# A hybrid decoder layer on eight cores: two x loads of tile 1 wait for another weight chunk, and the hand-written orders around them are laid anew

## The chip, the cores and the metric

The kernel runs on one Trainium2 chip, on all 8 of its cores. Each core computes two of the sixteen sequences with its own copy of the weights, and the cores exchange nothing. The metric is the device time of the slowest core, in microseconds (us). TensorE (PE, with its weight loads as PEld), VectorE (DVE), ScalarE (ACT) and GpSimd (POOL) each run their own instruction stream in order. SyncE (SP) only issues transfers, also in order. The weights are loaded from POOL's queue, x and the output from SP's queue.

## The reference, cut to what matters

```python
ada = silu(c) @ w_ada + b_ada ; shift, scale, gate = split(ada, 3)
h = rms_norm(x, norm_g) * (1 + scale) + shift
z = h @ w_in            # -> xl | gl | q | k | v | ga, 512 columns each
y_lru = rg_lru(causal_conv(xl)) * silu(gl)
q, k = per-head rms_norm(q), per-head rms_norm(k)
y_att = moba_attention(q, k, v) * silu(ga)   # own block of 256, and the top 3 past blocks
out = x + gate * (concat(y_lru, y_att) @ w_out)
```

x is (16, 2048, 1024) float32, w_in is (1024, 3072), w_ada (1024, 3072), w_out (1024, 1024).

## The kernel before, in words

A core's 4096 rows are cut into 8 tiles of 512 rows (tile n, n = 0 to 7), and a tile into 4 units of 128 rows. Every engine has a list of steps, written out as a string of letters (`PE_ORDER`, `ACT_ORDER`, `DVE_ORDER`, `POOL_ORDER`, `SP_ORDER`, from L81 on). A letter names a row of steps in `rows` (L116), and takes the next step of that row. An engine works through its list strictly in order, and each step begins with its waits. A step is written here as kind, tile, index:

- `xl n.i`: ACT squares and sums the unit of x (L618), DVE scales the sum (L730), POOL takes the power -0.5 (L977). `xn n.i`: DVE writes the normalized unit (L735). `tr`: PE transposes it and DVE applies scale and shift (L747).
- `zk n.i`, `zq n.i`: key and query features; eight matmuls of 512 columns on PE (L435 or L447), a square on ACT (L627), a copy on DVE (L762). `ss n.j` sums the squares of the heads (PE L476, DVE L767, POOL L982 takes the power -0.5), `rx n.j` widens the result (POOL L987), and `bc n.j` brings it back through PE (L481) so that DVE can multiply (L785). Here j is 4 to 7 for the keys and 0 to 3 for the queries. `km n.j` sums keys on DVE (L792).
- `zv`, `zg`, `zx`, `zl`: values, attention gate, LRU input and LRU gate. `cv`, `gr`, `gi`, `sq`, `gx`, `s1` to `s3`, `a2` are the LRU.
- `qk H.g`, `pv H.g`: scores and weighted values of a head pair H; `tri` masks on POOL (L994), `fin` divides on DVE (L922, L925), `fy` gates on POOL (L1004). `ou B.x` is the output projection of a block (PE L576).
- `gate 0.x` computes the residual gate from w_ada's last third. It needs the load `wg` (POOL's queue, L1012) on PE and the bias load `gl 0.0` (SP's queue, L1086) on DVE. `wo` loads w_out (L1019).
- On SP, `xd n.i` loads a unit of x (L1034), `yd` and `ht` are transposing transfers (L1055, L1049), `rl` loads x for the residual (L1080), `st` stores.

The weights come in this order on POOL's queue: w_ada, the value chunk of w_in, the key chunk, then the query chunk (`ld_wi[2]`), the attention-gate chunk (`ld_wi[5]`), two small LRU tensors, the LRU input chunk (`ld_wi[0]`), the LRU gate chunk (`ld_wi[1]`). `ld_k[7]` counts the last eighth of the key chunk. The wait on it at L1040 stands before every `xd`, and only acts at the first one, `xd 1.0`.

PE's short results share three PSUM banks `W`. A step takes the next bank in PE's list, and `gw` (L338) makes it wait until ACT and DVE have read the step three places before it. The order of PE's list so decides also which reader PE waits for.

Of the kernel before, what the change touches and what calls it, by code (L numbers as in the profile page):

```python
# [70 lines left out]
def first_groups():  # L71
# [7 lines left out]
G0 = first_groups()  # L79

PE_ORDER = (  # L81
    "ttaddddccchhhcichihicihchiioeifpfooeeglgkekcbfplhrbrpigjodgdboobpfkclcphojhcokopilchdipocfphodhfpipolkgiepicqgoo"
    "hpqkgciqoohqlgppeifoopqjcqphpfookqpleeiocpjchdpookhpclqipophooicpcdioopphcpoofphdhdooipicpcphooiphkogpieipopmoof"
    "peooqppqpngoopqoolppqpkoolgpfeoopgpepoopcpoojpchcpkhoopfiloomppdhdoojipqlcnpcpookpqphoopqipooqhpcpoopicoohppfpoo"
    "pdpoopfhpioopcpoohpikipoopldioopmpgpoolpqpoonpqpqpoogpoopgpkoopepoopeoopqppqooqpfpoopgopqpojpompkoopepoopepoolpf"
    "poopjpoopnlopqooppcpookphpoopgpooipggppgooefooppcooppcphoopcpoophlhoppofpooikpqooppcpkoolpiqqphopfcoophjpoqkpool"
# [3 lines left out]
    "epmdklpoopqpoopnqpooepqpopoopmpoopfoppjooplpoopqpoopekooppgooppfooppqpoopnjoopqpkpooppoopqpoopoppoqopolpepoopgpo"  # L90
    "opopoppooppoopgpoopoppooppopoopqooppqpooppooppoopqqppssssssss")
ACT_ORDER = (
    "aaaannnnccccbbbababbbmdegegddfifhjdhmbjmeikaafgmfccmmehbijbagmbhjimbkacbmegmcegmhimfdjbfammfhjbkifmadmembgmaehmd"
    "ijdmmbgbcmhmbjimkmbbmcmmbmegcmcambmbmhfmmdmmaemdjgmmlfmmaimmhmjifmkedmmfmdmabmgbmbhmmemicmjcgmiblmbmmhjmmkmmbmma"
    "bmmemgmcmmegmmbmmhmimcmmfmimjmmlammmfmfhmmjmmaddmmkmmmemfammgmhmmmmddmmiemmgmmlmjimmbmmmhmjfmmfkfmmdfaemmbgmmbmm"
    "bmmmmiegmmhjmmbhijmmkmebmagmmhmiemabmcjdgcbacchjdmidmbmckmbmbaegcmmbhmmbcmmfjeigbdmabhjmckiemdamfmffgmmbiehamgdm"
    "dmmcjmhbijbmmkmbmbmmbcmaegmbbmmegmmbhmijdmchmifmcjalkfmmfmmeammgfdidmmmdmcmmbmmmebmhmlbbmcmmbgmmjmmhijmmkmmcbmme"
    "gmbmegmmbmmimmhjfmdmhcjmmimlmkmmdmmmmmemgmmimmmmdmmhmmjfmmemmglmmmmmmhjmmmmkmmdmmimmmmmmmmfmmfmmmmmmmmmmmmmm")
DVE_ORDER = (
    "bcbcbcbcazzzzffjggfghbfhgfghbfghfghjhlhcimnmonllickojkuilpfdugpwdqbwhrbjksccoukqddirufjsfgpgobfcuhpfghqqrfsrmgug"  # L100
    "bnsohujicjhkmlnhfovigkbupvkhfcgvqvkrblhsciuvfopqgvevelujhlrjsfgofgibufhvghpcuffqhrpfgsigqmungrbhohfgfhcjguskhhlt"
    "ujblicvvmkunvbocvpkeiupqejlriklsfuogffjqgrhbtigshopuvpjcffivguhvqvgrsiqfhfbugrmnsogiumhfgnhhohpcutkvvubvckpkubll"
    "vvcjqvjqrkbsuvojtrlulesocevufgkphkkqulpkrsimfngoffujqgrjgspmhnvoifbhuvcivpqgrfsgbqocvhrhpbfhcjguslohefgieljuhlub"
    "fgpcvuvhqfrfsvgumngoufjhqbuvgfrgchujskhmhfnglovbfihvucgpvqrvhsbilkujpkckoqfrgeusbvohjleculvipfgufivvgqhpjfqfhrgu"
    "fggrshbsfhmgufngomhfgnholuhhctkbivijcpukpqrksvbiiokcluvleelqvjujfgtfgvuhfrfgishigoufvgvhpvhqurpsfjqrgmshngfoumfg"
    "hnhohkpujltvivpquilrsvuotvulqrjkpsvuovuvvqurlpkusqrksuvuvvvxxxyxy")
POOL_ORDER = (
    "aaaabecbcbcabcbbccabcfdhgdhdbcfagaddhgbacbhcdggbcdbacgbcdbcghghabcdadbchdgbcgbchgdabcgdbcbcgbacdbcbcedgadhgahgdd"
    "bcgbcdhggabcdhbgcdbbcdcabgcbcdhdgaghgdagddggadbgchhddbcbggcbdhahcabcbcdgabcdgbchhddgabcgddgbcgdbgcadbcbcgdgbachh"
    "bcdgadbcaggdghdhgbcbcdbcbcbdgcbbdccagbchhdadggadbcdbgcgbcdgbchbhdcgbdbcgcbcdhghgddgddghdghgddggdggdgii")  # L110
SP_ORDER = (
    "faacaaaecceafbfccbaccdabedcaebacddbacebcceadebabcccdcecccadcdeabceaccbdcedcbabedecdbeccaadbabebcacdccaccedcadecc"
    "fbecdacbedbcbacbccedcaceabdaebdbdccecedcdgeccceccddceeccccdccdcecegcdddddd")


# [45 lines left out]
def build_program():  # L161
# [18 lines left out]
    def sig(name, by=1):  # L180
        return Sig(es.enter_context(nc.semaphore(name)), by)
# [90 lines left out]
    ld_wi = [sig("ld_wi%d" % i, 16) for i in range(6)]  # L272
    ld_k = [sig("ld_k%d" % i, 16) for i in range(8)]
# [47 lines left out]
    def wn(*st):  # L321
        return wnum.get(st, "none")
# [704 lines left out]
    def sp(e):  # L1027
        w = Waits(e)
        e.dma_start(out=PAR[:], in_=par_d[:, :]).then_inc(ld_par.sem, ld_par.tick(0))
        e.dma_start(out=CST, in_=con_d[:, :]).then_inc(ld_con.sem, ld_con.tick(0))  # L1030

        def load_x(n, u):
            q = ld_x[3 if (n, u) == (0, 3) else xslot(n, u)]
            e.dma_start(out=xa(n, u), in_=x_d[(n * 4 + u) * 128:(n * 4 + u + 1) * 128, :]).then_inc(q.sem, q.tick(("x", n, u)))  # L1034
        for u in range(4):
            load_x(0, u)
        for st in sp_plan:
            k, n, i = st
            if k == "xd":
                w.wait_ge(ld_k[7], 0)  # L1040
                w.wait_ge(d_hn, (0, i) if n == 1 and i < 3 else (n, i - 1) if n > 1 and i else (1, 0) if n == 1 else (n - 1, 3))
                load_x(n, i)
            elif k == "ht":
                w.wait_ge(d_hn, (n, i))
                for z in ("zq", "zk", "zx", "zl"):
                    w.wait_ge(p_w, wn(z, n - 2, 3))
                for z in ("zv", "zg"):
                    w.wait_ge(p_w, wn(z, n - 2, i))
                e.dma_start_transpose(out=HT[:, n % 2, :, i * 128:(i + 1) * 128], in_=HN[:, i % 2, :]) \  # L1049
                    .then_inc(ld_h[i].sem, ld_h[i].tick((n, i)))  # L1050
            elif k == "yd":
                B, hp = i // 4, i % 4
                w.wait_ge(g_y, i)
                w.wait_ge(p_w, wn("ou", B - 2, 3))
                e.dma_start_transpose(out=YA[:, B % 2, hp, :].rearrange("p (a q) -> p a q", a=2),  # L1055
                                      in_=Y[:, hp, :, :].rearrange("p a q -> p (a q)")).then_inc(ld_y[hp].sem, ld_y[hp].tick(B))
            elif k == "st":
                J = n * 2 + i
                w.wait_ge(d_ot, (n, i * 2 + 1))
                e.dma_start(out=out_d[J * 128:(J + 1) * 128, :], in_=X[:, 1 + i, :]).then_inc(st_out[i].sem, st_out[i].tick(n))  # L1060
            elif k == "se":
                J = 30 + i // 2
                if i % 2:
                    w.wait_ge(d_ot, (15, i))
                else:
                    w.wait_ge(g_ra, i)
                e.dma_start(out=out_d[J * 128:(J + 1) * 128, i % 2 * 512:(i % 2 + 1) * 512],
                            in_=resid(15, i // 2)[:, i % 2 * 512:(i % 2 + 1) * 512]).then_inc(st_out[i // 2].sem, st_out[i // 2].tick(15 + i % 2))
            elif k == "rl":
                J = n * 2 + i  # L1070
                if n == 15:
                    w.wait_ge(d_hn, (7, 3))
                    if i:
                        w.wait_ge(ld_h[2], (7, 2))
                        w.wait_ge(ld_h[3], (7, 3))
                elif n:
                    w.wait_ge(st_out[i], n - 1)
                else:
                    w.wait_ge(d_hn, (1, 1 + i))
                o = e.dma_start(out=resid(n, i), in_=x_d[J * 128:(J + 1) * 128, :])  # L1080
                if n == 15:
                    o.then_inc(ld_z[i].sem, ld_z[i].tick(0))
                else:
                    o.then_inc(ld_x[1 + i].sem, ld_x[1 + i].tick(("r", n, i)))
            elif i == 0:
                e.dma_start(out=GATE[0:NSEQ, :], in_=bass.AP(bg_d.tensor, 0, [[0, NSEQ], [1, D]])).then_inc(ld_gate.sem, ld_gate.tick(0))  # L1086
# [95 lines left out]
```

## Time and profile before

| what | value |
|---|---|
| median of 3 runs | 796.46 us (795.68 to 797.06) |
| profiled execution, time | 799.21 us |
| profiled execution, span of the slowest core (core 4) | 797.7 us |
| spans of the 8 cores | 790.1 to 797.7 us |
| PE busy | 722.6 us, 91% of the span |
| ACT, DVE, POOL busy | 555.7, 523.1, 358.0 us |
| share of PE in the chain that ended last | 77% |

All times within the execution count from the first instruction of core 4. The profiled execution took 2.75 us more than the median, and 1.5 us of its own time lie outside the span. Engines are named as in the profile; a line such as L447 is a line of the kernel before. The page gives busy time by engine and the chain of waits; the trace answers with instructions in order of time, with busy time in chosen stretches, and with the time from issue to landing of transfers.

### The profile page before, as it was taken

How to read it: one execution, taken by the hardware profiler on the slowest of the kernel's cores; microseconds unless marked ns; L12 is line 12 of the kernel's file. 1: busy time of each engine (PE TensorE's matmuls, PEld its weight loads, DVE VectorE, ACT ScalarE, POOL GpSimd, SP SyncE). 2: the span in 40 equal slices, each digit the busy share in tenths (PEclk: the TensorE clock that was granted, in tenths of full speed). 3: DMA queues.
4: the chain of work that ended last, by engine and by line, in shares of the span. 5: the costliest groups of instructions: out<-in, count | busy, mean ns of one | idle time of the engine just before them, and what ended most of it. 6: DMA issues, size and time to landing. Idle time of an engine off the chain costs nothing.

```text
span 797.7 us, 20029 instructions; the slowest of 8 cores (790.1 to 797.7 us)
## 1 busy us (share of the span) xinstructions
PE 722.6 (91%) x6551; PEld 379.4 (48%) x6656; DVE 523.1 (66%) x1122; ACT 555.7 (70%) x737; POOL 358.0 (45%) x361
## 2 busy tenths in 40 slices
PE   0377999999999999999999999999999999999886
PEld 0333444444554555555555545444554555555443
DVE  0113787977777877756468868778878568844334
ACT  2132478666878778788899775667787678878871
POOL 9007257545663364421315667535762365312122
PEclk9997899999999999999999999999999999999998
DMA  8999868152345211254301531663033305011124
GB/s 163 180 175 177 131 120 199 47 149 44 98 103 142 62 62 58 71 148 122 97 6 26 142 90 49 186 149 80 28 98 106 90 32 120 32 33 60 35 67 163
DMA packets 68572, 78.56 MB, mean 98 GB/s; under 512 B 46068, under 2 KB 52340, under 8 KB 68472
## 3 DMA queue, kind: packets, MB, share of 16 engines
q1 hardware_dynamic: 58472, 62.07, 28.4%
q0 software_dynamic: 10000, 15.21, 13.0%
q8 instruction: 57, 0.93, 0.5%
q14 instruction: 43, 0.35, 0.1%
HBM read 65.19 MB, written 16.79 MB: 103 GB/s over the span
## 4 chain that ended last, share of the span: by engine, by line
PE 77%; DMA 7%; ACT 5%; issue 5%; DVE 3%; POOL 3%; SPq 0%; DVEq 0%; ACTq 0%; POOLq 0%
PE W L447 24%; PE W L576 12%; PE W L470 11%; PE OB L563 8%; PE S L536 8%; DMA WI<-w_in 4%; PE S L542 4%; ACT PT L696 3%; PE W L481 2%; DMA YA<-Y 2%; PE W L489 2%; PE W L494 1%; POOL RSC L982 1%; PE W L460 1%; PE W L435 1%
## 5 line engine op out<-in xcount | busy, mean ns | idle before, releaser
L696 ACT ACTIVATE PT<-S 128x1024 bf16<-128x1024 f32 x224 | 222.6, 1022 | 39.2 <-PE OB L563 18.9
L447 PE MATMUL W<-HT,WI 128*128 128x512 bf16 x945 | 230.1, 387 | 5.1 <-DVE SM L767 0.8
L994 POOL TENSOR_TENSOR PT<-PT,CB 128x512 bf16<-128x512 bf16 x64 | 78.7, 1229 | 217.2 <-ACT PT L692 217.2
L982 POOL TENSOR_TENSOR RSC<-SM 128x8 bf16<-128x8 f32 x64 | 114.8, 1794 | 94.2 <-DVE SM L767 89.1
L447 PEld LDWEIGHTS W<-HT,WI 128*128 128x128 bf16 x992 | 92.8, 99 | 104.1 <-issue 19.3
L563 PEld LDWEIGHTS OB<-KV,PT 128*128 128x128 bf16 x2176 | 91.3, 98 | 56.1 <-issue 32.1
L563 PE MATMUL OB<-KV,PT 128*128 128x65 bf16 x2176 | 110.6, 194 | 4.4 <-ACT PT L696 3.7
L470 PE MATMUL W<-WI,HT 128*128 128x512 bf16 x461 | 112.1, 386 | 1.4 <-issue 0.5
L536 PE MATMUL S<-QR,KV 64*128 64x256 bf16 (+1 forms) x1152 | 103.0, 267 | 5.8 <-ACT PT L696 4.3
L762 DVE COPY TMP<-W 128x512 f32<-128x512 f32 x64 | 43.9, 689 | 45.8 <-ACT SQ L627 43.5
L627 ACT ACTIVATE SQ<-W 128x512 bf16<-128x512 f32 x64 | 38.0, 597 | 45.2 <-PE W L447 33.2
L470 PEld LDWEIGHTS W<-WI,HT 128*128 128x128 bf16 x480 | 44.6, 99 | 49.6 <-issue 6.2
L542 PE MATMUL S<-UNST,CB 64*128 64x512 bf16 x352 | 67.0, 376 | 0.0
L536 PEld LDWEIGHTS S<-QR,KV 64*128 64x128 bf16 x1152 | 42.4, 94 | 48.8 <-issue 33.1
L640 ACT ACTIVATE TMP<-W 128x512 f32<-128x512 f32 x64 | 38.0, 597 | 36.8 <-PE W L470 17.0
L576 PE MATMUL W<-WO,YL 128*128 128x512 bf16 x223 | 58.5, 380 | 4.5 <-issue 1.7
L576 PE MATMUL W<-WO,YA 128*128 128x512 bf16 x237 | 61.5, 381 | 0.2
L998 POOL TENSOR_TENSOR LR<-LR 128x512 f32<-128x512 f32 x32 | 35.2, 1101 | 58.7 <-ACT LR L672 58.7
L692 ACT ACTIVATE PT<-S 128x768 bf16<-128x768 f32 x64 | 51.9, 810 | 13.3 <-PE S L536 9.1
L936 DVE TENSOR_TENSOR X<-OT,X 128x512 f32<-128x512 f32 x60 | 44.7, 745 | 12.1 <-DVE OT L933 5.7
L933 DVE TENSOR_TENSOR OT<-W,GATE 128x512 f32<-128x512 f32 x60 | 41.2, 687 | 16.7 <-PE W L576 15.6
L1004 POOL TENSOR_TENSOR Y<-FO,GA 128x256 bf16<-128x256 f32 x64 | 46.1, 723 | 13.1 <-DVE FO L925 12.4
(129 smaller groups left out, 1013.7 us busy)
## 6 DMA issues: line engine op xcount, KB each, us to landing
X<-x SPq DMA_DIRECT2D x62, 512.0 KB, 4.5
out<-X SPq DMA_DIRECT2D x30, 512.0 KB, 3.2
KV<-w_ada POOLq DMA_DIRECT2D x8, 512.0 KB, 24.0
WI<-w_in POOLq DMA_DIRECT2D x4, 1024.0 KB, 58.1
WI<-w_in POOLq DMA_DIRECT2D x16, 128.0 KB, 35.7
KV<-w_ada POOLq DMA_DIRECT2D x2, 1024.0 KB, 14.1
WO<-w_out POOLq DMA_DIRECT2D x1, 2048.0 KB, 23.1
YA<-Y SPq DMA_TRANSPOSE x64, 3.3
```

The source lines that it names most:

```text
L447: o = e.matmul(wb(st)[:, :], WI[:, kt, ft * 128:(ft + 1) * 128], HT[:, n % 2, kt, :], start=(kt == 0), stop=(kt == 7))
L470: o = e.matmul(wb(st)[:, :], HT[:, n % 2, kt, i * 128:(i + 1) * 128], WI[:, kt, c * 512:(c + 1) * 512], start=(kt == 0), stop=(kt == 7))
L536: o = e.matmul(S[g % 2][:, hl * 512 + c0:hl * 512 + c0 + 256 - q0], kk[r, :], q[r, q0:256], start=(slot == 0), stop=(slot == 1 and not mas ...
L542: o = e.matmul(S[g % 2][:, hl * 512:(hl + 1) * 512], bcast(CB[r:r + 64, c:c + 1], [[0, 128]]), bcast(UNST[r:r + 64, B % 2, :], [[0, 2], [1 ...
L563: o = e.matmul(OB[:, (qt * 2 + hl) * 65:(qt * 2 + hl + 1) * 65], PT[:, g % 2, c0:c0 + 128], VR[:, t, (hp * 2 + hl) * 65:(hp * 2 + hl + 1) ...
L576: o = e.matmul(wb(st)[:, :], lhs, WO[:, kt, nh * 512:(nh + 1) * 512], start=(kt == 0), stop=(kt == 7))
L692: e.activation(PT[:, g % 2, :].rearrange("p (a n) -> p a n", a=2)[:, :, 0:384], S[g % 2][:, :].rearrange("p (a n) -> p a n", a=2)[:, :, 0: ...
L696: e.activation(PT[:, g % 2, :], S[g % 2][:, :], AF.Exp).then_inc(a_ex.sem, a_ex.tick(g))
L936: e.tensor_tensor(xr, OT[:], xr, ALU.add).then_inc(d_ot.sem, d_ot.tick((B, i)))
L982: e.tensor_tensor(RSC[:, c:c + 8], sm(S_SSQS + c, S_SSQS + c + 8), bcast(sm(S_NHALF), [[0, 8]]), ALU.pow).then_inc(g_rsc.sem, g_rsc.tick(( ...
L994: e.tensor_tensor(p, p, bcast(TRI, [[0, 2], [0, 2], [1, 128]]), ALU.mult).then_inc(g_tri.sem, g_tri.tick(H))
L1004: e.tensor_tensor(Y[:, hp, :, :], FO[:, H % 2, :].rearrange("p (q d) -> p q d", q=2), GA[:, (B % 2) * 2:(B % 2) * 2 + 2, hp * 128:(hp + 1) ...
```

## The change

The wait ahead of the first `xd` is on the query chunk in place of the key chunk. The orders of all five engines are laid anew up to about step 117 of PE's list (tile 1, block 0). After that point the lists are the same as before. No instruction is added or removed.

```diff
@@ sp(e), step "xd"
-                w.wait_ge(ld_k[7], 0)
+                w.wait_ge(ld_wi[2], 0)
```

The letters, cut to the lines that change:

```diff
 PE_ORDER = (
-    "ttaddddccchhhcichihicihchiioeifpfooeeglgkekcbfplhrbrpigjodgdboobpfkclcphojhcokopilchdipocfphodhfpipolkgiepicqgoo"
-    "hpqkgciqoohqlgppeifoopqjcqphpfookqpleeiocpjchdpookhpclqipophooicpcdioopphcpoofphdhdooipicpcphooiphkogpieipopmoof"
+    "ttaddddccchhhciihcihcchihieoififeegolpgkekcbflophrbrgidopjgdboopbfkclchpoojhcpkilchdioocphpfdoohfppiklgiepicqhpg"
+    "oogqkciqoohqlgppeifoopqjcqphpfookqpleeiocpjchdpookhpclqipophooicpcdioopphcpoofphdhdooipicpcphooiphkogpieipopmoof"
 ACT_ORDER = (
-    "aaaannnnccccbbbababbbmdegegddfifhjdhmbjmeikaafgmfccmmehbijbagmbhjimbkacbmegmcegmhimfdjbfammfhjbkifmadmembgmaehmd"
+    "aaaannnnccccbbbbbababdmegegddfimfhdjhbjeikmafacmfgcmehmbjibamgbhjimbkcbmegmacegmhimfjdbafmmfhjbkifmadmembgmaehmd"
 DVE_ORDER = (
-    "bcbcbcbcazzzzffjggfghbfhgfghbfghfghjhlhcimnmonllickojkuilpfdugpwdqbwhrbjksccoukqddirufjsfgpgobfcuhpfghqqrfsrmgug"
-    "bnsohujicjhkmlnhfovigkbupvkhfcgvqvkrblhsciuvfopqgvevelujhlrjsfgofgibufhvghpcuffqhrpfgsigqmungrbhohfgfhcjguskhhlt"
+    "bcbcbbccjazzzzffgjgfhgfhhfggbfighfighlbhiihmncomllnkokujclfdpjpguwdwqhbkrbuscckodduqrfgfsbgpojfcuhpfghqqrfgsrmug"
+    "bnsohuchkjplhmfngvjoibikuvkhfcgvqvkrblhsciuvfopqgvevelujhlrjsfgofgibufhvghpcuffqhrpfgsigqmungrbhohfgfhcjguskhhlt"
 POOL_ORDER = (
-    "aaaabecbcbcabcbbccabcfdhgdhdbcfagaddhgbacbhcdggbcdbacgbcdbcghghabcdadbchdgbcgbchgdabcgdbcbcgbacdbcbcedgadhgahgdd"
+    "aaaabcbcbcbcbcbacebcdfaghdhbcdgadadghbgacbhcfdgbcbdabcgcdbcghghabcdadbchdgbcgbchgdabcgdbcbcgbacdbcbcedgadhgahgdd"
 SP_ORDER = (
-    "faacaaaecceafbfccbaccdabedcaebacddbacebcceadebabcccdcecccadcdeabceaccbdcedcbabedecdbeccaadbabebcacdccaccedcadecc"
+    "aacaafcaefcfcaacbcbecdabedcaebacddbacebcceadebabcccdcecccadcdeabceaccbdcedcbabedecdbeccaadbabebcacdccaccedcadecc"
```

Read as steps, these are the stretches that the prediction speaks of:

```
PE   before  zk0.0 zk0.1 zk0.2 ss0.4 ss0.5 ss0.6 zk0.3 bc0.4 zq0.0 ss0.7 bc0.5 ss0.0 bc0.6 zq0.1 bc0.7 ss0.1 zq0.2 ss0.2
             bc0.0 bc0.1 qk0.0 zg0.0 bc0.2 zx0.0 pv0.0 zx0.1 qk1.1 qk2.2 zg0.1 zg0.2 zl0.0 gi0.0 ...
PE   after   zk0.0 zk0.1 zk0.2 ss0.4 ss0.5 ss0.6 zk0.3 bc0.4 bc0.5 ss0.7 zq0.0 bc0.6 ss0.0 zq0.1 zq0.2 ss0.1 bc0.7 ss0.2
             bc0.0 zg0.0 qk0.0 bc0.1 zx0.0 bc0.2 zx0.1 zg0.1 zg0.2 zl0.0 qk1.1 gi0.0 pv0.0 ...
ACT  before  zk0.2 xl1.0 zk0.3 xl1.1 zq0.0 zq0.1 zq0.2 qk0.0 zg0.0
ACT  after   zk0.2 zk0.3 zq0.0 xl1.0 zq0.1 xl1.1 zq0.2 zg0.0 qk0.0
DVE  before  zk0.0 zk0.1 zx0.0 ss0.4 ss0.5 zk0.2 ss0.6 bc0.4 xl1.0 zk0.3 bc0.5 ss0.7 zq0.0 ss0.0 bc0.6 xl1.1 zq0.1 ss0.1 bc0.7 zq0.2
DVE  after   zk0.0 zk0.1 ss0.4 zx0.1 ss0.5 zk0.2 bc0.4 ss0.6 zk0.3 bc0.5 bc0.6 zq0.0 ss0.7 ss0.0 xl1.0 zq0.1 km0.4 ss0.1 bc0.7 zq0.2
POOL before  ss0.6 rx0.6 xl1.0 ss0.7 rx0.7 ss0.0 ss0.1 rx0.0 rx0.1 xl1.1 ss0.2 rx0.2 wg tri0.0 a20.0 fy0.0 ... ss0.3 rx0.3 wo ...
POOL after   ss0.6 rx0.6 ss0.7 rx0.7 ss0.0 rx0.0 ss0.1 xl1.0 rx0.1 ones ss0.2 rx0.2 tri0.0 wg xl1.1 fy0.0 ... a20.3 rx1.5 wo ...
SP   before  gl0.0 xd1.0 xd1.1 yd0.0 xd1.2 xd1.3 xd2.0 rl0.0 yd0.1 yd0.2 rl0.1 xd2.1 gl0.1 ht2.0 gl0.2 yd0.3 yd0.4 ht2.1 xd2.2
SP   after   xd1.0 xd1.1 yd0.0 xd1.2 xd1.3 gl0.0 yd0.1 xd2.0 rl0.0 gl0.1 yd0.2 gl0.2 yd0.3 xd2.1 xd2.2 yd0.4 ht2.0 yd0.5 ht2.1 rl0.1
```

Further on, ACT before has `sq0.1 xl2.1 zv1.2 zq1.0 qk6.8 zx1.0 cv1.0 qk6.9`, and after `sq0.1 zv1.2 zq1.0 qk6.8 zx1.0 cv1.0 qk6.9 xl2.1`. PE before has `tr1.0 zx0.2 pv1.1 gi0.1 ss0.3 gate0.0`, after `tr1.0 zx0.2 gi0.1 qk2.2 pv1.1 ss0.3 gate0.0`.

## Rows read from the trace of the kernel before

**Rows 1.** The page: busy time by engine with its share of the span, and the chain's shares.
```profile
PE 722.6 (91%) x6551; PEld 379.4 (48%) x6656; DVE 523.1 (66%) x1122; ACT 555.7 (70%) x737; POOL 358.0 (45%) x361
PE 77%; DMA 7%; ACT 5%; issue 5%; DVE 3%; POOL 3%; SPq 0%; DVEq 0%; ACTq 0%; POOLq 0%
```

**Rows 2.** Stretches of core 4: width; busy PE, PEld, DVE, ACT, POOL; clock; DMA share; GB/s.
```profile
70.00:80.00 10.00, 7.01 (x44) 3.23 (x44) 4.28 (x11) 1.19 (x2) 7.11 (x8) 0.83 1.14 163
80.00:90.00 10.00, 9.88 (x53) 4.53 (x54) 5.71 (x11) 4.12 (x7) 3.95 (x5) 0.83 0.89 130
```

**Rows 3.** Issues by POOL and SP; then transfers: KB, us from issue to landing.
```profile
14.32 2.10 POOL L966 DMA_DIRECT2D WI<-w_in  x2
...
17.15 2.13 POOL L966 DMA_DIRECT2D WI<-w_in  x2
...
52.25 1.16 SPq L1034 DMA_DIRECT2D X<-x  x2
...
X<-x SPq DMA_DIRECT2D x1, 512.0 KB, 8.8
...
WI<-w_in POOLq DMA_DIRECT2D x1, 1024.0 KB, 48.7
...
WI<-w_in POOLq DMA_DIRECT2D x1, 1024.0 KB, 54.2
...
WI<-w_in POOLq DMA_DIRECT2D x1, 1024.0 KB, 62.0
```

**Rows 4.** PE in order of time, 61 to 92 us: start, length, line, operands, idle before.
```profile
61.03 3.58 PE L435 MATMUL W<-HT,WI 128*128 128x512 bf16 x8
64.83 2.79 PE L447 MATMUL W<-HT,WI 128*128 128x512 bf16 x8
...
70.54 3.12 PE L447 MATMUL W<-HT,WI 128*128 128x512 bf16 x7 [0.22 <-DVE SM L767]
...
79.95 3.30 PE L470 MATMUL W<-WI,HT 128*128 128x512 bf16 x8
...
91.23 2.15 PE L447 MATMUL W<-HT,WI 128*128 128x512 bf16 x7
```

**Rows 5.** DVE and POOL in order of time, the same stretch.
```profile
65.22 0.75 DVE L785 SCALAR_TENSOR_TENSOR KV<-TMP,SM,W 128x512 bf16<-128x512 f32 x1 [3.78 <-PE W L481]
68.72 0.16 DVE L767 TENSOR_SCALAR SM<-W 128x8 f32<-128x8 f32 x1
...
64.01 1.63 POOL L982 TENSOR_TENSOR RSC<-SM 128x8 bf16<-128x8 f32 x1
...
70.86 0.61 POOL L987 COPY RSXH<-RSC 128x512 bf16<-128x512 bf16 x1 [0.19 <-POOL RSC L982]
```

**Rows 6.** PE and ACT in order of time, 100 to 146 us.
```profile
103.33 0.24 PE L476 MATMUL W<-CB,SQ 128*128 128x2 bf16 x4 [0.62 <-DVE HT L747]
...
137.42 1.89 PE L447 MATMUL W<-HT,WI 128*128 128x512 bf16 x8 [0.84 <-ACT KV L635]
...
135.64 1.06 ACT L618 ACTIVATE HN<-X 128x1024 bf16<-128x1024 f32 x1 [0.45 <-DMA X<-x]
```

**Rows 7.** Gate and w_out: landings, and the PE steps that read them.
```profile
KV<-w_ada POOLq DMA_DIRECT2D x2, 1024.0 KB, 14.1
WO<-w_out POOLq DMA_DIRECT2D x1, 2048.0 KB, 23.1
...
103.56 1.89 PE L499 MATMUL W<-KV,SMB 128*2 128x512 bf16 x8
...
152.66 1.02 PE L576 MATMUL W<-WO,YL 128*128 128x512 bf16 x4 [0.22 <-issue]
```

**Rows 8.** The gate's first step on DVE; SP's issues before it; one x landing.
```profile
104.56 0.69 DVE L871 TENSOR_SCALAR GATE<-GATE 2x1024 f32<-2x1024 f32 x1
...
101.24 13.97 SPq L1034 DMA_DIRECT2D X<-x  x3
...
X<-x SPq DMA_DIRECT2D x1, 512.0 KB, 5.3
```

## The prediction

> **What bounds the kernel now.** I read the page first: PE is busy 91% of the span and holds 77% of the chain that ended last [rows 1]. The time can change only where PE idles or runs at the lower clock, for no instruction is added or removed. Next come the stretches. From 70 to 80 us PE is busy 7.01 of 10 us, at a mean clock of 0.83. From 80 us on it is full (9.88 of 10) [rows 2]. So the start-up up to 80 us is where an order can still win something; behind it PE runs through a fixed list, and whatever lead it has at 155 us, where the lists become the same, it carries to the end.
>
> Then the transfers, to see whether the start-up waits for weights. The first x load of tile 1 was issued at 52.25, when the last key piece had landed, and landed 8.8 us later, at 61.05 [rows 3]. The query chunk was issued at 14.3 and took 48.7: it landed at 63.0. The attention-gate chunk, the second of that pair of issues: 15.2 + 54.2 = 69.4. The LRU input chunk: 17.2 + 62.0 = 79.2 [rows 3]. PE's first query step starts at 64.83, 1.8 us after its chunk, and the first attention-gate step at 79.95, 10.5 us after its own [rows 4]. **No weight is what PE waits for between 57 and 80 us**; it waits for the ladder of square, sum, POOL's power, and bc. One rung on POOL costs 1.63 + 0.19 + 0.61 = 2.43 us [rows 5], and there are seven before attention can begin.
>
> **Part 1, the wait.** Between 52.2 and 63.0 us the queues brought 2 MB of query weights (float32 in memory) and 1 MB of x, 3.6 us per MB; the next 2 MB took from 63.0 to 69.4, 3.2 per MB. With x out of the way the query chunk lands at 52.2 + 6.4 to 7.2, about 59. The x loads then share the engines with the attention-gate chunk, land at 59 + 8.8 = about 68, and that chunk lands at 69.4 as before, since the same bytes are in by then. Gain by itself: nothing, as PE can't start `zq 0.0` before 65. Cost: x is 7 us later. On ACT `xl 1.0` is now queued behind the square of `zq 0.0`, which below ends at 71.0, so x has 3 us of slack. If it came later than that, the square of `zq 0.1` behind it would wait, and PE's `ss 0.1` with it, one for one. I take zero; the bounds are 0 and +2.
>
> **Part 2, the ladder.** The head is unchanged up to `zk 0.3`: 61.03 to 64.6, eight matmuls in 3.58 us, which is the 1.2 GHz level [rows 4] (at 2.4 GHz a step shows 1.89 us [rows 6], and the next starts some 0.15 before its end). `bc 0.4` ends at 65.04 as before and DVE multiplies from 65.22 to 65.97 [rows 5]. Now DVE has `ss 0.6` behind that multiply, so POOL's power for it starts at 66.2, not at 64.01 [rows 5]: **2.2 us lost**. `bc 0.5` needs the bank of `ss 0.6`: 66.2. `ss 0.7` waits for the copy of `zk 0.3` (66.8). `zq 0.0` starts at 67.0 against 64.83 [rows 4], and still at the lower clock, since PE has idled more: it ends at 70.3. DVE has `ss 0.7` behind `bc 0.6` and the copy of `zq 0.0`, so at 72.1 against 68.72 [rows 5]; PE idles from 70.6 to 72.3.
>
> From here the new order earns it back. `zq 0.1` starts at 72.4 (before 70.54), but `zq 0.2` follows it without a stop at 74.1, where `bc 0.7` and `ss 0.1` stood between them before. POOL meanwhile does `ss 0.7` to `rx 0.0` in two rungs, 72.3 to 77.2. DVE reads `zq 0.2` by 77.9, `ss 0.2` and `bc 0.0` follow, and `zg 0.0` starts at 78.4 against 79.95 [rows 4]. Then `zg 0.0`, `qk 0.0`, `bc 0.1`, `zx 0.0` (81.0, chunk there at 79.2), `bc 0.2` (POOL's last rung ends at 82.5), `zx 0.1`, `zg 0.1`, `zg 0.2` stand back to back, and `zl 0.0` starts at 88.0. Before it started at 91.23 [rows 4], with 0.6 us of qk and pv done first that now come later. Lead at the upper clock throughout: 91.2 - 0.6 - 88.0 = 2.6 us.
>
> The clock is the open term. Before, PE fell to 1.2 GHz after its stops at 68 to 70 and at 77 to 80 us: the steps at 70.54 and 79.95 took 3.12 and 3.30 us [rows 4]. Each such step costs 3.3 - 1.9 = 1.4 us. The new order has stops at 70.6 and 76.4. With no slowed step the lead is 2.6, with one 1.2, with two -0.2. I take one, for two stops of the same length as before can cost at most two steps, and the new ones are a little shorter: **lead 1.2 us**, bounds -1.6 (three slowed) and +2.6.
>
> **Part 3, after 100 us.** PE stopped 0.62 us for DVE before `ss 0.3` and 0.84 us for ACT's copy of `zv 1.2` [rows 6]. The first is now filled by `gi 0.1`, `qk 2.2` and `pv 1.1`. The second came from `xl 2.1`, a square that itself waited 0.45 us for x and held `zv 1.2` back by 1.06 us more [rows 6]; it now comes six steps later, though there it can delay `zv 1.3`. Of 1.46 us I count **1.0**; bounds 0 and 1.5.
>
> **Part 4, transfers moved.** `wg` now follows `tri 0.0` on POOL, which follows the last rung at 82.5: issued at about 84. With 14.1 us to landing [rows 7] and a second issue behind the first it is there at about 99, and the x loads of tile 1 may by then share the engines with it and make it 1 or 2 us later. PE's gate step ran at 103.56 [rows 7], and with the lead at 101.5: hidden, or short by some tenths. `wo` moves from between `rx 0.3` and `xl 1.2`, near 107, to behind `rx 1.5`, near 133. It took 23.1 us beside several x loads; `wg`, of the same size in two halves, took 14.1 for each [rows 7]. So it lands between 148 and 156, against `ou 0.0` at 152.66 less the lead of 2.2 [rows 7]. The traffic of the new stretch is one x load and two transposes, so I take 150.5, just hidden. For both together I charge **0.3 us**; bounds 0 and 4.
>
> **The sum** against the profiled execution: -1.2 - 1.0 + 0.3 = -1.9 us, so 797.3 where it was 799.21. That execution lies 2.75 above the median; the same step on the median gives 796.46 - 1.9 = **794.6 us**.
>
> **The rivals.** First, *nothing to be seen*: the two slowed steps return, the part after 100 us gives its 1.0 and the transfers take some of that: 0 to -1.3, about 796.0. For it speaks that each rung is set by POOL's 2.43 us, which no order shortens.
>
> Second, *slower by DVE's order*: `ss 0.6` and `ss 0.7` sit behind multiplies that wait for PE, and PE waits for their banks. If PE idles long enough to run `zq 0.1`, `zq 0.2` and `zg 0.0` all at 1.2 GHz, the three cost 4.2 us, and the lead of 2.6 becomes -1.6. If Part 3 then gives nothing and the transfers take their 0.3, that is +1.9: 798.4 us. The change turns slower, Part 3 counted in, once `zl 0.0` starts after 90.6 + 1.0 - 0.3 = 91.3.
>
> Third, *slower by w_out*: if `wo` takes its old 23.1 us, it lands at 155.9 and holds `ou 0.0` and PE's whole list for 155.9 - 150.5 = 5.4 us; less the lead of 2.2 that is +3.2: 799.7. It decides as soon as the landing passes 152.7.
>
> Fourth, *the gate's bias*. Two x loads issued at 101.24 took up to 5.3 us [rows 8]. `gl 0.0` is now issued right behind those two; DVE read it at 104.56 [rows 8]. Issued at 102.3, it is in time if its 8 KB overtake the x loads and need under 2.3 us. If it lands with them, at 101.9 + 5.3 = 107.2, DVE stands 2.7 us, of which PE sees about 1 at `zl 0.2`, whose bank waits for the gate's read: 795.6. The Trainium skill, DMA: Bandwidth & Descriptors, Queues, rings and completion order, says that each DMA engine consumes the descriptors of a ring in order, which speaks for the later landing; no row before shows a small load behind a large one.
>
> Fifth, the change may do more than I trace: DVE's sums of keys move into its stops, and less waits behind them after 85 us. That would be -4, 792.5.
>
> **How the numbers follow.** Forecast (faster by 0.9 to 3.2 us, centre 1.9) 0.45; nothing to be seen 0.24; DVE's order 0.12; w_out 0.10; the bias 0.04; more gain 0.05. A measurement of this kernel can tell about 0.2%, 1.6 us, from no change. Of the forecast's 0.45 some 0.37 lies past that bound and 0.08 within; with the larger gain faster is 0.42. Slower is 0.10 of DVE's order and w_out's 0.10. The same is 0.08 + 0.24 + 0.02 + 0.04 = 0.38. The range reaches from 791.5 (past the forecast's best, inside the larger gain's tail) to 799.3 (DVE's order whole, and w_out except its worst); it leaves out about 0.15.
>
> **What would show it.** In the changed profile: SP's first x issue near 59 and x landed by 69; ACT's first square of tile 1 at about 71; `zq 0.0` at 67, `zq 0.2` directly behind `zq 0.1`; `zg 0.0` at 78.4 to 79.6; POOL's power for `ss 0.6` at 66.2; no stop of PE at `ou 0.0`; the gate's first step on DVE without a wait for a transfer. It is wrong if PE runs at the lower clock after 80 us for longer than before, or if w_out lands after 151.

## The result, and the profile after

The kernel after takes 801.2 us (median of 7 runs), the kernel before 797.06 in the same runs: a ratio of 1.0056, with an interval of 1.0040 to 1.0072. **It is slower by 0.56%, 4.5 us on the median of before.** I had forecast 794.6, a gain of 1.9 us; the sign is wrong, and the time lies outside the range. Some executions of every kernel run several per cent longer, with the cores of one half of the chip at a lower clock; they are left out of all ratios and averages here.

The page of after: its head, busy time by engine, and the chain's shares.
```profile
span 798.7 us, 20131 instructions; the slowest of 8 cores (791.0 to 798.7 us)
...
PE 728.0 (91%) x6656; PEld 377.3 (47%) x6656; DVE 523.4 (66%) x1122; ACT 556.0 (70%) x737; POOL 360.4 (45%) x361
...
PE 76%; DMA 7%; ACT 4%; DVE 4%; issue 4%; POOL 3%; SPq 0%; DVEq 0%; ACTq 0%; POOLq 0%
```

Beside [rows 1] nothing here tells of a loss: the same share of PE, and a chain alike within a point. The slowest core is now core 2. The loss has to be looked for by stretches. PE of core 2: width, busy time, clock, DMA share, GB/s; below it, core 2 of before.
```profile
70.00:80.00 10.00, 6.53 (x48) 1.00 1.15 171
80.00:90.00 10.00, 10.00 (x57) 0.98 0.69 103
...
100.00:120.00 20.00, 16.57 (x107) 0.91 0.24 73
...
160.00:200.00 40.00, 37.72 (x249) 0.96 0.33 96
```
```profile
100.00:120.00 20.00, 19.18 (x134) 1.00 0.72 140
160.00:200.00 40.00, 39.04 (x279) 1.00 0.39 96
```

The start-up looks as hoped. From 70 to 80 us PE is busy 6.53 us at full clock, where it was busy 7.01 at 0.83 [rows 2]. The losses come behind it: 3.4 us idle from 100 to 120 us, at a clock of 0.91, where before idles 0.8 us at 1.00, and 2.3 us idle from 160 to 200 us, where before idles 1.0. PE of core 2 in order of time (start, length, line, operands, idle before and what ended it) shows both parts.
```profile
65.62 0.59 PE L481 MATMUL W<-CB,RSXH 128*128 128x128 bf16 x4 [1.27 <-DVE SM L767]
...
66.35 3.31 PE L447 MATMUL W<-HT,WI 128*128 128x512 bf16 x8
...
71.67 0.24 PE L476 MATMUL W<-CB,SQ 128*128 128x2 bf16 x4 [1.78 <-DVE SM L767]
71.78 3.61 PE L447 MATMUL W<-HT,WI 128*128 128x512 bf16 x16
...
77.65 0.24 PE L476 MATMUL W<-CB,SQ 128*128 128x2 bf16 x4 [1.80 <-DVE TMP L762]
...
78.00 1.89 PE L470 MATMUL W<-WI,HT 128*128 128x512 bf16 x8
...
87.48 1.97 PE L447 MATMUL W<-HT,WI 128*128 128x512 bf16 x8
...
100.18 1.89 PE L499 MATMUL W<-KV,SMB 128*2 128x512 bf16 x8 [0.27 <-DMA KV<-w_ada]
...
107.62 3.16 PE L447 MATMUL W<-HT,WI 128*128 128x512 bf16 x8 [3.19 <-DVE GATE L875]
...
130.28 0.38 PE L481 MATMUL W<-CB,RSXH 128*128 128x128 bf16 x4 [0.59 <-POOL RSXH L987]
...
140.27 1.89 PE L470 MATMUL W<-WI,HT 128*128 128x512 bf16 x8 [0.60 <-DVE SM L767]
...
146.84 0.59 PE L494 MATMUL W<-LR,WBD 128*128 128x512 bf16 x2 [1.40 <-DVE LR L840]
...
153.55 1.02 PE L576 MATMUL W<-WO,YL 128*128 128x512 bf16 x4
...
163.97 2.74 PE L447 MATMUL W<-HT,WI 128*128 128x512 bf16 x8 [2.19 <-DVE YL L811]
```

`zq 0.1` and `zq 0.2` stand back to back at the upper clock (sixteen matmuls in 3.61 us, where before seven took 3.12 [rows 4]); `zg 0.0` is at 78.00, `zl 0.0` at 87.48. Then two new long stops. `zl 0.2` waits 3.19 us for the gate's bias step on DVE, and then runs at 1.2 GHz (3.16 us against 1.89). `zq 1.2` waits 2.19 us for DVE's read of `zl 1.2`. `ou 0.0` at 153.55 has no stop: w_out was in time.

DVE of core 2 in order of time shows where the first stop comes from.
```profile
104.94 1.68 DVE L871 TENSOR_SCALAR GATE<-GATE 2x1024 f32<-2x1024 f32 x1 [3.25 <-DMA GATE<-bg]
106.80 0.68 DVE L875 SCALAR_TENSOR_TENSOR GATE<-W,GATE 2x512 f32<-2x512 f32 x1 [0.17 <-DVE GATE L871]
```

And SP of core 2, issues in order of time:
```profile
58.12 0.90 SPq L1034 DMA_DIRECT2D X<-x  x2
...
97.43 0.99 SPq L1034 DMA_DIRECT2D X<-x  x2
98.48 0.57 SPq L1086 DMA_DIRECT2D GATE<-bg  x1
```

The 8 KB of the bias were issued at 98.48, behind two x loads, and DVE got them at 104.94, 6.5 us later. In before DVE took them at 104.56 with no wait [rows 8].

To compare kernels I measure on each core between four fixed steps of PE's list: its first key step `zk 0.0`, the first gate step, `ou 0.0` and `ou 0.2`. Medians of the eight cores of one profiled execution, and the sum on the slowest, in us. E13, an experiment further below, has the same lists and the same wait as before over these stretches; it was profiled on its own:

| | `zk 0.0` to gate | gate to `ou 0.0` | `ou 0.0` to `ou 0.2` | sum, largest of a core |
|---|---|---|---|---|
| before | 50.74 | 48.81 | 10.03 | 111.4 (core 6) |
| after | 47.83 | 49.81 | 12.36 | 115.5 (core 2) |
| after less before | -2.91 | +1.00 | +2.33 | +4.2 |
| E13 | 48.34 | 48.75 | 10.02 | 109.3 (core 5) |

**Between the profiled executions of before and after the median core loses about 0.4 us up to `ou 0.2` (-2.91 + 1.00 + 2.33), and the slowest core 4.2.** The second and third columns can be relied on: before and E13 agree in them within 0.1 us. The first can't be read from one execution. The same start-up took 50.74 us in before, 50.14 in E7, 49.66 in E6 (its bias load alone moved) and 48.34 in E13; the new start-up took 47.69 to 48.41 in the eleven executions that have its orders (all of them medians of eight cores). By the averages of these medians the gain is 1.6 us and not 2.9. The granted clock from 60 to 100 us varies with it: 0.78 to 0.91 on the cores of before, 0.83 to 0.96 on those of E13.

Nor is 0.4 us what a typical core loses. Over all executions the eight cores' spans average 795.0 us in after (7 executions) and 792.7 in before (27, recorded with E1), and the slowest core's 799.1 and 795.5: **the average core loses 2.3 us, the slowest 3.6**, and the metric is the slowest core.

### The profile page after: what moved, and what is told of

Read it like the earlier page. It is cut to its first block, busy times and chain, and to the rows that moved or that the text cites. A ratio compares the mean times of both kernels' runs of the same rounds, so it can differ in the third digit from the quotient of the medians.

```text
span 798.7 us, 20131 instructions; the slowest of 8 cores (791.0 to 798.7 us)
## 1 busy us (share of the span) xinstructions
PE 728.0 (91%) x6656; PEld 377.3 (47%) x6656; DVE 523.4 (66%) x1122; ACT 556.0 (70%) x737; POOL 360.4 (45%) x361
## 4 chain that ended last, share of the span: by engine, by line
PE 76%; DMA 7%; ACT 4%; DVE 4%; issue 4%; POOL 3%; SPq 0%; DVEq 0%; ACTq 0%; POOLq 0%
PE W L447 23%; PE W L576 12%; PE W L470 10%; PE OB L563 8%; PE S L536 8%; PE S L542 4%; DMA KV<-w_ada 4%; ACT PT L696 2%; PE W L481 2%; PE W L494 2%; PE W L489 2%; POOL RSC L982 1%; PE W L460 1%; PE W L435 1%; DMA YA<-Y 1%
## 5 line engine op out<-in xcount | busy, mean ns | idle before, releaser
L447 PE MATMUL W<-HT,WI 128*128 128x512 bf16 x992 | 236.9, 384 | 5.5 <-DVE GATE L875 3.2
L982 POOL TENSOR_TENSOR RSC<-SM 128x8 bf16<-128x8 f32 x64 | 114.7, 1793 | 101.5 <-DVE SM L767 96.4
L576 PE MATMUL W<-WO,YL 128*128 128x512 bf16 x240 | 62.2, 382 | 2.3 <-DMA YA<-Y 1.2
```

The source lines that it names most:

```text
L447: o = e.matmul(wb(st)[:, :], WI[:, kt, ft * 128:(ft + 1) * 128], HT[:, n % 2, kt, :], start=(kt == 0), stop=(kt == 7))
L576: o = e.matmul(wb(st)[:, :], lhs, WO[:, kt, nh * 512:(nh + 1) * 512], start=(kt == 0), stop=(kt == 7))
L982: e.tensor_tensor(RSC[:, c:c + 8], sm(S_SSQS + c, S_SSQS + c + 8), bcast(sm(S_NHALF), [[0, 8]]), ALU.pow).then_inc(g_rsc.sem, g_rsc.tick(( ...
```

## The experiments

My theory after the result: the start-up gain of 2.9 us is real, and two new waits behind it take it back, the late bias (E2) and the bank of `zl 1.2` (E1). The rival: the new orders as a whole, or the new wait of the x loads, carry the loss.

### E1: the bank alone (after, `zl 1.2` put back behind `ou 0.1` on PE)

```diff
- PE  zl1.1 qk8.12 qk8.13 zl1.2 ou0.1 gr1.1 zq1.2
+ PE  zl1.1 qk8.12 qk8.13 ou0.1 gr1.1 zl1.2 zq1.2
```

> The changed kernel with one PE step put back: zl 1.2 stands behind ou 0.1 and gr 1.1 again, as in the kernel before. Theory A (two stops added by the new orders: PE's zq 1.2 waits 2.19 us for DVE's zl 1.2 on every core, and the gate's bias lands late): the stretch from ou 0.0 to ou 0.2 falls from 12.36 to 10.0 us on every core, the median by about 2.3 us, the ratio to the kernel before from 1.0056 to about 1.0027. Theory B (the later x loads are the cause): no change, 1.0056, as PE would wait somewhere else for the same thing. Theory C (the time is lost to the clock or to the spread between cores): the stretch shrinks, but the slowest core doesn't move.

Measured: 1.0037 (1.0022 to 1.0053). `ou 0.0` to `ou 0.2` falls from 12.36 (the median) to 10.96 us on all cores, not to 10.0. PE of E1's slowest core keeps a smaller stop:
```profile
159.56 3.61 PE L447 MATMUL W<-HT,WI 128*128 128x512 bf16 x16 [0.78 <-DVE YL L811]
```

PE's short results share three banks, and a step waits for the reader of the step three places before. In after that is, for `zq 1.2`, the step `zl 1.2`, and DVE reads `zl 1.2` only behind its work on `ou 0.1`. In E1 it is, for `zl 1.2`, the step `zl 1.1`, since `ss 1.1` has moved ahead of that one; and on DVE the sums `km 1.4` and `km 1.5`, 0.67 us each, both stand between `ou 0.0` and the read of `zl 1.1`, where before has `km 1.5` alone. In before the step three places ahead of `zl 1.2` is `ss 1.1`, long read. E9, below, takes this place from before on PE and on DVE, and needs 10.02 us: PE's order is the cause of 1.4 us (E1), and the two orders together of the rest; which of them makes the last 0.9 was not tried.

### E2 and E3: the bias alone, and both

```diff
- SP  xd1.0 xd1.1 yd0.0 xd1.2 xd1.3 gl0.0 yd0.1
+ SP  gl0.0 xd1.0 xd1.1 yd0.0 xd1.2 xd1.3 yd0.1
```

> The changed kernel with one SP step put back: the bias load of the gate, gl 0.0, is issued first again. Theory A: DVE's first gate step no longer waits for a transfer, the stretch from the gate step to ou 0.0 falls from 49.8 (53.4 on the worst core) to about 48.8 us on all cores, the slowest core gains most: 1 to 3 us, ratio about 1.003 to 1.004. Theory B: at most 0.3 us, since the x loads and all else are as late as before.

> Both steps put back. Theory A: both stops go, and the 2 to 3 us won in the start-up stay: faster than the kernel before by 1 to 2.5 us, ratio 0.997 to 0.999. Theory B: still slower than before. If one stop only hid the other, the gain of both is less than the sum of the two single ones.

Measured: E2 1.0024 (1.0012 to 1.0036), E3 1.0012 (1.0002 to 1.0022). With the bias first, gate to `ou 0.0` is 48.84 us on every core where after had 49.63 to 53.37 (one core, that saw no stop, 48.84). The bias costs 0.32%, the bank 0.19%, both 0.44% of the 0.56% (differences of the ratios; E2's interval lies apart from that of after, E1's overlaps it, so the bank's share needs E7 beside it). What is left, 0.12%, is at the edge of what these runs can tell, but no start-up gain shows either: the cores' average span in E3 is 793.5 us, against 792.7 in before.

### E6 and E7: the same two edits put into before

```diff
- SP  gl0.0 xd1.0 xd1.1 yd0.0 xd1.2 xd1.3 xd2.0
+ SP  xd1.0 xd1.1 yd0.0 xd1.2 xd1.3 gl0.0 xd2.0
```

> The kernel before with one SP step moved: the bias load gl 0.0 behind xd 1.3, where the changed kernel has it. Theory A: DVE's first gate step, at 104.6 us before, waits until the bias lands behind the two x loads, at 106 to 107.5; PE loses 0 to 2 us, ratio 1.000 to 1.0025. Theory B: no effect, the bias lands in time as it is small.

```diff
- PE  pv7.11 ou0.1 gr1.1 zl1.2 zq1.2
+ PE  pv7.11 zl1.2 ou0.1 gr1.1 zq1.2
```

> The kernel before with one PE step moved: zl 1.2 ahead of ou 0.1 and gr 1.1, as the changed kernel has it. Theory A: the stretch from ou 0.0 to ou 0.2 grows from 10.03 to about 11.4 us on every core (the 1.4 us that putting it back gave in the changed kernel), ratio about 1.0018. Theory B: no effect.

Measured: E6 1.0039 (1.0027 to 1.0051), E7 1.0060 (1.0041 to 1.0079). In E6 gate to `ou 0.0` takes 51.54 us (50.70 to 53.60 by core), 2.7 more than in before. First DVE, then PE of E6's core 1:
```profile
107.58 0.68 DVE L871 TENSOR_SCALAR GATE<-GATE 2x1024 f32<-2x1024 f32 x1 [3.92 <-DMA GATE<-bg]
```
```profile
109.37 0.38 PE L481 MATMUL W<-CB,RSXH 128*128 128x128 bf16 x4 [2.27 <-DVE GATE L875]
```

In E7 `ou 0.0` to `ou 0.2` takes 13.59 us (12.39 to 14.03 by core), 3.6 more. Its slowest core, PE:
```profile
162.13 2.64 PE L447 MATMUL W<-HT,WI 128*128 128x512 bf16 x7 [2.22 <-DVE YL L811]
...
165.42 1.36 PE L576 MATMUL W<-WO,YL 128*128 128x512 bf16 x4
```

The stop is 2.2 us as in after, and the steps behind it run partly at 1.2 GHz. Each edit alone makes before slower by as much as the whole change did, or nearly: causes, then, and not companions.

### E4 and E5: the wait for the query chunk

```diff
-                w.wait_ge(ld_k[7], 0)
+                w.wait_ge(ld_wi[2], 0)
```

> The kernel before with the new wait alone: its first xd waits for the query chunk, all orders as before. ACT then has xl 1.0 ahead of the square of zk 0.3 while x lands at about 68 us, not 61. Theory A: the new wait is harmless only with the new ACT order; here PE's zk 0.3 square, and the ladder behind it, is late by 3 to 5 us, slower by up to that. Theory B says slower too, and that the changed kernel suffers from the same; what tells them apart is whether ACT waits for x here and not in the changed kernel.

> The changed kernel, all its orders kept, with the wait put back to the key chunk: x of tile 1 arrives 6 us earlier, the query chunk up to 4 us later. Theory A (the new wait itself does nothing once ACT's order allows for it): the same as the changed kernel within 0.1%, ratio 1.0045 to 1.0067; from PE's first key step to the gate step 47 to 49 us as before the edit. Theory B (the later x loads cost): faster than the changed kernel by over 0.2%. If the wait gives something, it is slower.

E4 is before with this line alone; E5 is after with the line undone. Measured: E4 1.0068 (1.0055 to 1.0081), E5 1.0056 (1.0027 to 1.0085). In E4 `zk 0.0` to gate takes 56.20 us, 5.5 more than in before. ACT of E4's core 1:
```profile
69.53 1.06 ACT L618 ACTIVATE HN<-X 128x1024 bf16<-128x1024 f32 x1 [11.07 <-DMA X<-x]
...
73.24 1.06 ACT L618 ACTIVATE HN<-X 128x1024 bf16<-128x1024 f32 x1 [2.08 <-DMA X<-x]
```

Before's list has ACT square the x unit ahead of `zk 0.3`, so with x late ACT stands 11 us, and PE behind it. After's list has it behind `zq 0.0`, and there neither a cost nor a gain of the wait shows: E5 has the same ratio as after, if with an interval of 0.3% to either side, and 48.16 us to the gate against 47.83. So the later x loads aren't what makes after slow. The wait costs 5 us without the new ACT order, and with it is worth nothing that these runs can tell.

### E8 to E11: keeping the new start, and the orders of before behind it

Each engine's list begins as in after and goes on as in before from a step where both have done the same work; the bias goes first. The cuts of E8 are early (PE's step 68, `zk 1.0`), those of E9 late (PE 102, ACT 83, DVE 118, POOL 56, SP 20), so that only the end around `ou 0.0` is before's:

```diff
- PE  zq1.1 ou0.0 ss1.1 pv7.11 zl1.1 qk8.12 qk8.13 zl1.2 ou0.1 gr1.1 zq1.2
+ PE  zq1.1 ou0.0 zl1.1 qk8.12 qk8.13 ss1.1 pv7.11 ou0.1 gr1.1 zl1.2 zq1.2
- DVE ou0.0 zx1.2 cv1.1 km1.4 xl2.2 km1.5 zl1.1 fin0.7 ou0.1 zl1.2
+ DVE cv1.1 ou0.0 km1.5 ss1.1 zl1.1 xl2.2 fin0.7 gi1.0 ou0.1 zl1.2
```

> The changed kernel's orders up to about 120 us (PE up to zk 1.0) with the new wait, and the orders of the kernel before from there on; the bias load first. Theory A: it keeps the start-up's gain (gate step 47.8 to 48.2 us after the first key step, where the kernel before needs 49 to 52), and loses nothing behind it (gate step to ou 0.0 48.8, ou 0.0 to ou 0.2 10.03): faster than the kernel before by 1 to 2.5 us, ratio 0.997 to 0.999. Theory B: slower than the kernel before, as the changed kernel is.

> The changed kernel's orders until shortly before ou 0.0 (PE up to gi 1.0, DVE up to fin 0.6), the kernel before's from there on PE, ACT and DVE, and the bias load first. Against both steps put back, this also moves DVE's two key sums behind zl 1.1 and zl 1.2's reader. Theory A: the stop of 0.78 us ahead of zl 1.2 goes, ou 0.0 to ou 0.2 takes 10.03 us, not 10.96; the start-up's gain stays: 0.999 to 1.000 of the kernel before. If a new stop arises at the seam, 1.001 or above.

Measured: E8 1.0058 (1.0039 to 1.0077), E9 1.0012 (1.0000 to 1.0023). E8 keeps the start (48.22 us) and loses 2.9 us between the gate step and `ou 0.0`, most of it in a stop of 0.84 to 2.60 us just behind the place where its lists are joined. PE of its core 3:
```profile
130.03 0.38 PE L494 MATMUL W<-LR,WBD 128*128 128x512 bf16 x1 [2.52 <-DVE LR L840]
```

E9 has the start (48.11), the middle (48.86) and the end (10.02) as good as either kernel, 2.6 us ahead of before's profiled execution in sum (and level with E13's, 107.1), and is still no faster. PE of its slowest core, 1, tells why:
```profile
174.31 1.86 PE L576 MATMUL W<-WO,YL 128*128 128x512 bf16 x4 [3.18 <-DMA YA<-Y]
175.96 1.91 PE L576 MATMUL W<-WO,YA 128*128 128x512 bf16 x4
```
SP of the same core:
```profile
159.38 0.51 SPq L1060 DMA_DIRECT2D out<-X  x1
162.99 0.33 SPq L1034 DMA_DIRECT2D X<-x  x1
163.37 1.22 SPq L1049 DMA_TRANSPOSE HT<-HN  x1
164.68 0.51 SPq L1080 DMA_DIRECT2D X<-x  x1
166.53 0.34 SPq L1060 DMA_DIRECT2D out<-X  x1
166.96 1.69 SPq L1055 DMA_TRANSPOSE YA<-Y  x1
```

`ou 1.0` waits for the transposed block `yd 0.7`. POOL had its input done at 160.1, but SP issues it at 166.96, since it stands behind `xd 2.3`, `ht 2.2`, `rl 1.0` and `st 0.1`, and those wait for inputs of their own. **A PE that comes earlier only waits longer there**: the stop is 0.97 to 3.18 us on seven cores of E9, and 0.16 to 0.84 on seven cores of before. After has it too (2.71 us on its core 5).

E10 puts `wo` back where before has it; E11 gives SP before's order from its tenth step on.

```diff
E10
- POOL ss0.3 rx0.3 tri2.2 ... a20.3 rx1.5 wo0.0 tri5.7
+ POOL ss0.3 rx0.3 wo0.0 tri2.2 ... a20.3 rx1.5 tri5.7
E11
- SP  gl0.0 xd1.0 xd1.1 yd0.0 xd1.2 xd1.3 yd0.1 xd2.0 rl0.0 gl0.1 yd0.2 gl0.2 yd0.3 xd2.1 xd2.2
+ SP  gl0.0 xd1.0 xd1.1 yd0.0 xd1.2 xd1.3 yd0.1 xd2.0 rl0.0 yd0.2 rl0.1 xd2.1 gl0.1 ht2.0 gl0.2
```

> The kernel of e9 with the w_out load back at its old place on POOL's queue, behind rx 0.3. If the late w_out load crowds the transposes between 135 and 165 us and so costs later (PE waits 1.0 us for a transposed block near 174 us), this is faster than e9 by up to 1 us. If w_out is harmless where the change has it, the same within 0.1%, or slower, as it then shares the engines with the x loads.

> The kernel of e9 with SP's order of the kernel before from its tenth step on (yd 0.4 and ht 2.0 no longer behind xd 2.2). If the wait for a transposed block near 174 us comes from SP's order, it falls from 1.0 to 0.7 us or below and the kernel is faster by 0.3 to 1 us than e9; otherwise the same.

Measured: E10 1.0026 (1.0013 to 1.0039), E11 1.0067 (1.0047 to 1.0086). The early `wo` is no better (49.45 us from the gate to `ou 0.0`). With E11's SP order w_out does come late. PE of E11's core 3:
```profile
154.83 1.87 PE L576 MATMUL W<-WO,YL 128*128 128x512 bf16 x4 [4.64 <-DMA WO<-w_out]
```
Its transfer (KB, us from issue to landing), from the DMA view of the same core:
```profile
WO<-w_out POOLq DMA_DIRECT2D x1, 2048.0 KB, 23.9
```
In after, from the page:
```profile
WO<-w_out POOLq DMA_DIRECT2D x1, 2048.0 KB, 17.0
```

So my third rival names a real danger, which after escapes by its own SP order: 17.0 us, landed at 150.7, where I had 150.5.

### E12 to E14: `yd 0.7` issued as soon as it can be

```diff
- SP  st0.0 xd2.3 ht2.2 rl1.0 st0.1 yd0.7 xd3.0
+ SP  st0.0 yd0.7 xd2.3 ht2.2 rl1.0 st0.1 xd3.0
```

E12 is E9 with this, E13 before with it, E14 E3 with it.

> The kernel of e9 with one SP step moved: the transposing transfer yd 0.7 right behind st 0.0, so ahead of xd 2.3, ht 2.2, rl 1.0 and st 0.1. In e9 POOL had written its input at 160.1 us, SP issued it at 167.0 behind waits for DVE, it landed 7.2 us later, and PE's ou 1.0 waited 3.2 us for it and then ran at half clock. Theory A2 (the start-up's gain is given back at this block): the wait near 174 us is gone on all cores, and the kernel is faster than the kernel before, 0.997 to 0.999. Rival: the lead is lost at other places too, then the wait moves on and the ratio stays at 1.000 to 1.001.

> The kernel before with the same SP step moved. There PE waits only 0.2 to 0.7 us at ou 1.0. Theory A2: faster by at most 0.7 us, ratio 0.999 to 1.000, so less than in e12.

> The changed kernel with zl 1.2 and the bias load put back (e3), and yd 0.7 moved as in e12. Theory A2: it drops below e3's 1.0012 by 0.1 to 0.2%, to 0.999 to 1.000; against e12 it keeps the stop of 0.78 us ahead of zl 1.2, so it is 0.1% slower than e12.

Measured: **E12 0.9979 (0.9968 to 0.9990)**, E13 0.9987 (0.9973 to 1.0000), E14 1.0012 (1.0000 to 1.0023). In E12 the issue is 6.6 us earlier, and the stop is gone on all eight cores. SP and PE of its core 1:
```profile
160.36 1.18 SPq L1055 DMA_TRANSPOSE YA<-Y  x1
```
```profile
171.21 1.02 PE L576 MATMUL W<-WO,YL 128*128 128x512 bf16 x4
172.07 1.03 PE L576 MATMUL W<-WO,YA 128*128 128x512 bf16 x4
```

`ou 0.2` to `ou 1.0` falls from 12.90 us in E9 to 11.14, and the median from 797.87 to 795.14 us. E12 is faster than both kernels. Of its 0.21% the transfer alone, without the new start, gives 0.13% (E13, whose interval touches 1, and whose stop at `ou 1.0` is gone on all cores too). E12 against E13, run side by side, is what the new wait and the new lists up to `ou 0.0` are worth once that stop is out of the way: the times average 795.1 and 796.2 us, the cores' spans 791.0 and 792.0. **That is about 1 us**, clear of the noise in the cores' average (each is known to some 0.3 us), not in the ratios, whose intervals overlap. E14 misses what I expected. In its profiled execution the stop at `ou 1.0` is gone on all cores and only the 0.78 us before `zl 1.2` remain, yet its timed runs are no faster than E3's. Why is open, and it keeps the worth of this transfer from being settled.

## Why the prediction was wrong, point by point

**Parts 1 and 2, the start-up: right in direction, and about right in size.** I had a lead of 1.2 us, and some 2.1 at the gate step (101.5 for 103.56), where the stop before `ss 0.3` is gone. The two profiled executions show 2.91 there, but the same lists of before vary by 2.4 us from one execution to the next; the averages of the executions give 1.6, E12 against E13 about 1. Core 2 of after has `zq 0.0` at 66.35 (67.0 forecast), `zg 0.0` at 78.00 (78.4), `zl 0.0` at 87.48 (88.0), POOL's power for `ss 0.6` at 65.51 (66.2), ACT's first x square of tile 1 at 70.26 (about 71), SP's first x issue at 58.12 (59); `zk 0.0` itself is some 0.7 us earlier on this core than on core 4 of before. The stops I named are there, 1.78 and 1.80 us. I charged one slowed step behind them. `zg 0.0` took 1.89 us on six cores of after and 2.80 and 3.19 on the others, where all eight cores of before took 3.14 to 3.47, and those of E6, E7 and E13, with the same start, 2.97 to 3.56: this is the step that the new order saves.

The wait at zero: right, as far as E5's interval tells; and E4 shows the condition, which I had named (its cost when ACT's square comes before its x): 5.5 us.

**Part 3 is one of the two steps that failed**: "Of 1.46 us I count 1.0; bounds 0 and 1.5". I listed the stops that go, and for no stop asked what comes at the same place; the lower bound 0 excludes a loss for no reason. The 0.62 us before `ss 0.3` did go, which is part of the lead at the gate step. The 0.84 for `zv 1.2` went as well, but from the gate to `ou 0.0` E2, with the bias in time, takes 48.84 us and before 48.81. Core 2 of before, PE in order of time, the stops for other engines behind the gate step:
```profile
128.59 0.38 PE L481 MATMUL W<-CB,RSXH 128*128 128x128 bf16 x4 [0.50 <-POOL RSXH L987]
...
136.24 1.89 PE L447 MATMUL W<-HT,WI 128*128 128x512 bf16 x8 [0.71 <-ACT KV L635]
139.06 0.40 PE L536 MATMUL S<-QR,KV 64*128 64x256 bf16 x4 [0.67 <-ACT PT L696]
144.80 0.38 PE L494 MATMUL W<-LR,WBD 128*128 128x512 bf16 x1 [0.69 <-ACT LR L652]
```
They sum to 2.57 us; those of after, 0.59, 0.60 and 1.40, to 2.59. The order has exchanged one set of stops for another of the same size: gain nothing. And at the end of the reordered stretch, which I never went through by its banks, `zq 1.2` waits 2.19 us on all eight cores: +2.33 us where I had none. E1 and E7 show that this comes from `zl 1.2` ahead of `ou 0.1`.

**Part 4 is the other: the bias stood in the fourth rival, and at nothing in the sum.** `wg` and `wo` went as forecast: the gate step's stop for w_ada is 0.27 us on core 2 and none elsewhere (0.3 charged for it and w_out together), w_out landed at 150.7. But the bias is no rival with a chance of 0.04; by E2 it is the larger of the two losses, 0.32%, some 2.5 us. Two x loads ahead of an 8 KB load held it up: 6.5 us from issue to DVE. The Trainium skill, DMA: Bandwidth & Descriptors, Queues, rings and completion order, says that a DMA engine consumes a ring's descriptors in order, and the trace agrees: the two x loads landed 6.1 and 6.9 us after their issues on core 2, the second at about 104.8, and DVE took up the bias at 104.94; and in E6, where it follows the same two loads, DVE stands 3.92 us for it on core 1. I had put that rule down and then let a guess that 8 KB might overtake outweigh it, with nothing in the trace for the guess. I had DVE standing 2.7 us and PE 1: measured on DVE 0.73 to 3.25, on PE none to 3.19 us, six cores 0.74 to 1.39. And I priced the typical core, where the metric takes the worst: core 2 lost 3.19 us plus 1.3 for the step at 1.2 GHz.

**The first rival** (nothing to be seen) fell: its two slowed steps didn't return on most cores, and the loss is clear of the noise. So did **the second** (DVE's order, slowed steps before `zl 0.0`): `zl 0.0` started at 87.48, not after 91.3. **The third** didn't occur, but E11 shows it. **The fifth** (more gain than I trace) has nothing that speaks for it.

**What I left out altogether** is where a lead ends. That PE carries to the end whatever lead it has at 155 us is wrong by E9 against E12: at `ou 1.0` a transfer waits in SP's list, which no lead of PE brings forward. By the medians of the stretches added up, E9 and E12 reach `ou 0.2` alike, 107.0 and 107.1 us behind `zk 0.0`, and `ou 1.0` at 119.9 and 118.2.

Of the 3.6 us that the slowest core's span loses, 2.3 fall on the average core; the other 1.3 are spread, for the slowest core stands 4.1 us above the average in after and 2.8 in before. Core 2 of the profiled execution, with the longest bias stop, is such a core. Why one core's bias stop is 3.19 us and another's none was not tried.

## What to carry to other kernels

Where a fixed order is laid anew, go through the new list to its very end by the rule that makes a step wait (here: the reader of the step three places before), and price what appears as carefully as what goes; a stretch that only gains is one that hasn't been read. Issue a load of a few KB ahead of the large ones, or count it as landing with them. Then look for the next thing that a lead runs into, and price every stop on the worst core: one of 3.2 us cost it another 1.3 us here in a slowed step. And before a gain of 2 us in a start-up is believed, profile the old kernel's start-up more than once: here it varied by more than that.

## What the runs showed of the hardware that I had not expected

- A load of 8 KB behind two of 512 KB on SP's queue took 6.5 us from its issue to DVE. The page of after gives 4.1 us for the median x load of 512 KB; so its place in the queue told here, and not its size.
- After a stop of 2.19 us the granted clock fell on some cores and not on others. The same `zq 1.2` behind the same stop of 2.19 us took 2.74 us on core 2 and 1.89 on core 5 of the same execution. PE of core 5 in order of time:
```profile
158.23 1.89 PE L447 MATMUL W<-HT,WI 128*128 128x512 bf16 x8 [2.19 <-DVE YL L811]
...
174.09 1.87 PE L576 MATMUL W<-WO,YL 128*128 128x512 bf16 x4 [2.71 <-DMA YA<-Y]
```
On that core the clock fell at the next stop instead: four matmuls of `ou 1.0` in 1.87 us, against 1.02 at the upper level. So a stop that all cores share can still spread them.
